# Expert phases of a two-block transformer: each later expert block loaded as two transfers of 1 MB

## The edit

Expert blocks that take the slot of another expert block of the same phase, except the last one of each phase, are loaded in two transfers of 1 MB (rows 0 and 1, then rows 2 and 3; 8 KB on each partition). TensorE raises a new semaphore, `first_halves_used`, with the last matmul of the second row of each block whose slot such a block takes. SyncE waits for it and issues the first transfer, which raises `arrived[s]`, then waits for the whole block as before and issues the second, which raises a new semaphore of the slot, `rest_arrived[s]`. TensorE waits for the first half ahead of a block and for the second ahead of its third row.

```diff
-        place, before, landed = {}, {}, {}
+        place, before, landed, halved = {}, {}, {}, {}
...
-        holder, turns = [None] * SLOTS, [0] * (SLOTS + 3)
+        holder, turns, rest_turns = [None] * SLOTS, [0] * (SLOTS + 3), [0] * SLOTS
...
             landed[name] = 16 * turns[s]
+            gone = before.get(name)
+            if name[0] == "x" and name not in LAST_BLOCKS and gone and gone[0:3] == name[0:3]:
+                rest_turns[s] += 1
+                halved[name] = 16 * rest_turns[s]
         last_job = {}
+        half_gone = [before[name] for name in halved]
...
+        rest_arrived = [flag(f"second_half_in_slot_{s}") for s in range(SLOTS)]
...
-                        yield half, expert_rows(name)
+                        yield half, expert_rows(name), name
+
+                def row_awaited(name, k):
+
+                    if name in halved and k == 2:
+                        eng.wait_ge(rest_arrived[place[name]], halved[name])
+
+                def row_used(name, k, ins):
+
+                    if name in half_gone and k == 1:
+                        ins.then_inc(flag("first_halves_used"), 1)
...
-                    for half, w in blocks_of(e, which):
+                    for half, w, name in blocks_of(e, which):
...
                         for k in range(4):
+                            row_awaited(name, k)
                             for q in range(G):
                                 ins = mm(banks[M * q:M * q + M, which, 0:W], xc[:, 4 * half + k, :],
                                          w[k][:, W * q:W * q + W], start=(half == 0 and k == 0),
                                          stop=(half == 1 and k == 3), skip_group_check=True)
+                            row_used(name, k, ins)
                         ins.then_inc(flag("experts_pe"), 1)
...
-                    for half, w in blocks_of(e, 2):
+                    for half, w, name in blocks_of(e, 2):
...
+                            row_awaited(name, k)
...
+                            row_used(name, k, ins)
                         ins.then_inc(flag("experts_pe"), 1)
...
+                if name in halved:
+                    l, i = name[1:].split("_")
+                    src = t["experts"][int(l), int(i) // 6, int(i) % 6]
+                    s = place[name]
+                    eng.wait_ge(flag("first_halves_used"), half_gone.index(before[name]) + 1)
+                    eng.dma_start(ring[:, s, 0:2 * FF], src[:, 0:2 * FF]).then_inc(arrived[s], 16)
+                    release(name)
+                    eng.dma_start(ring[:, s, 2 * FF:4 * FF], src[:, 2 * FF:4 * FF]).then_inc(rest_arrived[s], 16)
+                    continue
                 release(name)
```

## The program it belongs to

```python
def expert_choice_ffn(h, w_router, w1, w3, w2):
    n_tok, d = h.shape[1], h.shape[2]
    cap = EC_FACTOR * n_tok // N_EXPERTS
    aff = jax.nn.softmax(jnp.einsum('bnd,de->bne', h, w_router).astype(jnp.float32), axis=-1)
    gate, idx = lax.top_k(jnp.swapaxes(aff, 1, 2), cap)
    xs = jax.vmap(lambda hb, ib: hb[ib])(h, idx)
    a = jnp.einsum('becd,edf->becf', xs, w1)
    b = jnp.einsum('becd,edf->becf', xs, w3)
    y = jnp.einsum('becf,efd->becd', jax.nn.silu(a) * b, w2) * gate[..., None].astype(h.dtype)
```

## Baseline

| | |
|---|---|
| median of 3 runs | 1936.23 us (1935.08 to 1941.06) |
| the profiled execution's own time | 1937.56 us |
| its span, first to last instruction | 1935.7 us |
| TensorE busy | 1717.3 us (89%) |
| VectorE busy | 653.4 us (34%) |
| ScalarE busy | 336.6 us (17%) |
| packets of the queue that SyncE feeds | 72.9% of the 16 engines' span |
| read from HBM | 579.78 MB |
| mean granted TensorE clock | 0.963 |

### Its profile

The page is one execution under the profiler, slowest core; times in us unless marked ns, Lnnn a source line. Parts: engine busy times, 40 slices in busy tenths (PEclk is TensorE's granted clock), DMA queues, the critical chain, the costliest instruction groups (busy, mean ns, idle before and its releaser), DMA issues.

```text
span 1935.7 us, 24254 instructions
## 1 busy us (share of the span) xinstructions
PE 1717.3 (89%) x10416; PEld 1067.7 (55%) x10416; DVE 653.4 (34%) x1387; ACT 336.6 (17%) x714; POOL 74.2 (4%) x82
## 2 busy tenths in 40 slices
PE   7999999999999999989988888989999755665787
PEld 5557688888888546453333332347677323232354
DVE  3796145587842146141111111353133000010013
ACT  3301240100101234021101102022232100000101
POOL 0001121000000000000000000000140000000000
PEclk8999999999999999999999999999999888787899
DMA  9689325777653033169999999994435999999996
GB/s 398 275 352 390 136 88 199 287 297 286 269 217 142 1 135 132 44 228 414 428 428 428 428 427 428 427 423 154 155 131 209 427 427 427 427 428 427 427 426 262
DMA packets 43882, 582.40 MB, mean 301 GB/s; under 512 B 4864, under 2 KB 5248, under 8 KB 7936
## 3 DMA queue, kind: packets, MB, share of 16 engines
q1 hardware_dynamic: 43776, 580.85, 72.9%
HBM read 579.78 MB, written 1.05 MB: 300 GB/s over the span
## 4 chain that ended last, share of the span: by engine, by line
PE 57%; DMA 34%; DVE 6%; ACT 1%; issue 1%; SPq 0%; DVEq 0%; POOL 0%; ACTq 0%
PE banks L703 35%; DMA ring<-in_experts_dram 32%; PE banks L1313 7%; PE banks L1360 4%; PE banks L1176 3%; DMA ring<-in_weights_dram 2%; DVE ring L2108 2%; PE banks L987 1%; PE banks L688 1%; PE banks L1033 1%; PE banks L615 1%; DVE small L2538 1%; PE banks L624 1%; PE banks L1056 1%; PE banks L1458 0%
## 5 line engine op out<-in xcount | busy, mean ns | idle before, releaser
L1313 PE MATMUL banks<-ring,arena 128*32 128x256 f32 (+1 forms) x2944 | 375.5, 509 | 131.3 <-DMA ring<-in_experts_dram 131.3
L703 PE MATMUL banks<-hT,ring 128*128 128x256 f32 (+1 forms) x1744 | 394.7, 387 | 3.0 <-ACT hT L1658 1.8
L703 PEld LDWEIGHTS banks<-hT,ring 128*128 128x128 f32 x1744 | 330.0, 190 | 66.2 <-issue 21.2
L1313 PEld LDWEIGHTS banks<-ring,arena 128*32 128x32 f32 (+1 forms) x2944 | 139.6, 131 | 347.3 <-issue 192.4
L2108 DVE SCALAR_TENSOR_TENSOR ring<-ring 128x1024 f32<-128x1024 f32 x192 | 238.6, 1243 | 9.9 <-DMA ring<-in_weights_dram 1.2
L1360 PE MATMUL banks<-ring,arena 128*32 128x256 f32 (+1 forms) x1536 | 186.6, 486 | 36.4 <-DMA ring<-in_experts_dram 36.4
L2767 DVE TENSOR_TENSOR arena<-arena,banks 128x512 f32<-128x512 f32 (+1 forms) x32 | 17.7, 554 | 454.2 <-PE banks L1313 454.2
L703 PE MATMUL banks<-arena,ring 128*128 128x256 f32 (+2 forms) x720 | 150.5, 370 | 3.7 <-POOL arena L2901 1.6
L703 PE MATMUL banks<-ring,hT 128*128 128x512 f32 (+1 forms) x384 | 145.9, 540 | 0.9 <-DMA ring<-in_weights_dram 0.9
L1360 PEld LDWEIGHTS banks<-ring,arena 128*32 128x32 f32 (+1 forms) x1536 | 70.2, 126 | 137.9 <-issue 91.2
L703 PEld LDWEIGHTS banks<-arena,ring 128*128 128x128 f32 (+1 forms) x720 | 130.9, 188 | 23.4 <-POOL arena L2901 2.0
(11 more groups left out here) (337 smaller groups left out, 1262.8 us busy)
## 6 DMA issues: line engine op xcount, KB each, us to landing
ring<-in_experts_dram SPq DMA_DIRECT2D x185, 2048.0 KB, 30.5
ring<-in_weights_dram SPq DMA_DIRECT2D x73, 2048.0 KB, 10.1
ring<-in_weights_dram SPq DMA_DIRECT2D x8, 1408.0 KB, 7.2
arena<-in_experts_dram SPq DMA_DIRECT2D x2, 2048.0 KB, 8.2
ring<-in_experts_dram SPq DMA_DIRECT2D x8, 512.0 KB, 28.9
ring<-in_weights_dram SPq DMA_DIRECT2D x2, 1152.0 KB, 26.6
cT<-in_ctx_dram SPq DMA_DIRECT2D x2, 1024.0 KB, 9.1
ring<-in_weights_dram SPq DMA_DIRECT2D x2, 1024.0 KB, 19.0
```

Of the source, the lines that this page charges most:

```text
L703: ins = mm(dst, a, b, start=(i == 0), stop=(i == len(terms) - 1))
L1313: ins = mm(banks[M * q:M * q + M, which, 0:W], xc[:, 4 * half + k, :], w[k][:, W * q:W * q + W], start=(half == 0 and k == 0), stop=(half ...
```

## Expected

Full DMA engines at 426 to 428 GB/s were taken to bound both expert phases. l = 0 (-1.75 +5.5 -2.4 = +1.35) and l = 1 (-0.9 +5.95 = +5.05) gave +6.4, so 1942.6 us, range 1935.5 to 1949.5.

## Measured

Slower: a run takes 0.53% more time than it did.

The changed kernel has a median of 1947.36 us (1943.47 to 1949.94, 5 runs), the kernel before one of 1936.39 us (1935.08 to 1941.06, 5 runs). The ratio is 1.0053 [1.004, 1.0067]: 11 us slower. The forecast was 1942.6 in 1935.5 to 1949.5, with just over half of the chance (0.51) on clearly slower; the sign and the range held, the size came out 5 us too small. The profiled execution of the changed kernel took 1949.94 us (span 1948.1).

What follows compares the result with a forecast made beforehand.

Steps and rivals of the forecast that it cites:

- The cost in mid-phase: Both expert phases' middles: each halved block costs 0.07 us more, ends 0.035 and 0.085; +5.5 in l = 0, +5.95 in l = 1.
- the quarters' 410 GB/s: Rate while l = 0's last block lands in four 4 KB-row transfers; 0.215 us more per 2 MB, 0.072 per added transfer.
- The cheap cut: Rival for both phases: one more transfer costs under 0.03 us, giving 1933.6 us, counted up to 1939.4; chance 0.24.
- The start of l = 0: Queue filling near 883 us: first half issued 1.8 us earlier, gain 1.75 us, ends 0 and 2.45.
- the 5.0 us of the earlier trace rows: Landing time of a 1 MB transfer on an idle queue, used to put l = 0's first half in at 887.9.
- the expected 0.9 us: Start of l = 1, engines idle until the first block is done: gain 0.9 us, ends 0 and 1.1.
- The end of l = 0: After the last DMA wait, x0_89: only 1.8 us of matmuls follow the landing; gain 2.4 us, ends 1.0 and 2.45.
- The end of l = 1: The last landing sets the end whatever TensorE saves; gain 0, with 0.15 us as the far end.
- Waits and issues: Added TensorE waits and 171 more SyncE issues of 0.33 us cost nothing; issues stall up to 2.5 us each.
- The rival of a line that is too long: Mid-phase: over ten transfers in line cost 0.15 us a block, 415 GB/s or less, 1955.8 us; chance 0.08.
- unhidden starts: Rival: each added transfer's 2.9 us start isn't hidden, 171 times, +496, 2432 us; chance 0.01.
- ends that aren't won: Rival: pairs start badly from idle and l = 0's end waits move only 1 us; +10.5, 1946.7 us; chance 0.1.

Runs made afterwards that it cites:

- after_again: The changed kernel itself, run once more with nothing altered; 1948.16 us, ratio 1.0048 to the kernel before.
- after_third: The changed kernel itself, profiled a third time with nothing altered; 1947.42 us in one run, beside 1937.56 for the kernel before.
- cut_only: Changed kernel without early room and split waits: both 1 MB transfers issued once the whole old block is used up; 1950.15 us, ratio 1.0061.
- no_early_room: Changed kernel with split waits kept, but both transfers issued only once the whole old block is used up; 1946.95 us, ratio 1.0047.
- no_split_wait: Changed kernel with early room kept, but TensorE waits for both halves ahead of a block; 1946.27 us, ratio 1.0048.
- tail_only: Changed kernel with only blocks 93, 88, 89 and 94 of each phase halved; 1935.58 us, ratio 0.9995.
- quarters: cut_only with four transfers of 512 KB for each block, rows of 4 KB; 1978.06 us, ratio 1.0204.
- cut_by_partitions: cut_only with the block cut between partitions 63 and 64: two 1 MB transfers of 64 rows of 16 KB; 2759.71 us, ratio 1.4233.
- wide_tail_72: wide_tail with the joined pairs of l = 1 ended at block 71 instead of 87; 1934.74 us, ratio 0.9978.
- wide_tail: Kernel before with block pairs joined (4 MB, 32 KB rows) from block 30 to 87, plus tail_only's four halved blocks; 1934.81 us, ratio 0.9985.
- apart_one: Whole-block waits, one 2 MB transfer per block with 8 KB rows, halves 1 MB apart in HBM; 1948.31 us, ratio 1.0051.

## Looking back

### Why the prediction was right, and where it was off

**The cost in mid-phase: right, in size too.** 0.07 us a block was taken from the quarters' 410 GB/s in the earlier trace rows divided by three; measured are 0.074 and 0.072. Of the rows that gave 0.035, 0.072 and 0.083, the one with all engines at work was the right one. The 0.035 of the earlier trace rows came from a stretch with a share of 0.49, and the 2.4 us of the earlier trace rows, with an error of 0.1, could not show a difference of 0.04. The cheap cut is refuted by every run that loads all later blocks with rows of 8 KB. What I did not know is now settled: it is the row, not the transfer. From the windows, a packet on one of 16 engines takes 16 times its bytes by the rate: 160 ns for 4 KB (409 GB/s), 311 for 8 KB (421), 613 for 16 KB (427.5, between 427 and 428), 1219 for 32 KB (430). Each step of 4 KB is 151 ns, and about 9 ns remain over for a row of any of these lengths. A halved block has 8 more rows on each engine, 8 times 9 = 72 ns. By the Trainium skill, DMA: Bandwidth & Descriptors, section "Why small descriptors are slow (HBM only)", a packet's fixed overhead is about 3 beats. The estimate that I made from it, 0.028 us a block, is 2.6 times too small here: a fixed time for each packet fits this trace, its size of 3 beats doesn't.

**The start of l = 0: the failed step.** I took 1.75 us for an earlier issue and it gave nothing. SyncE's issues and their landings there, in the changed kernel, and a window:

```profile
886.69 0.33 SPq L1625 DMA_DIRECT2D ring<-in_experts_dram  x1
ring<-in_experts_dram SPq DMA_DIRECT2D x1, 1024.0 KB, 7.0
...
888.40 0.33 SPq L1627 DMA_DIRECT2D ring<-in_experts_dram  x1
ring<-in_experts_dram SPq DMA_DIRECT2D x1, 1024.0 KB, 7.7
...
885.00:890.00 5.00, 5.00 (x26) 1.66 (x24) 0.00 (x0) 1.32 (x4) 0.00 (x0) 1.00 1.00 336
```

The first half was issued 1.7 us ahead of the second, as predicted, but landed after 7.0 us, not 5.0, and the second at 888.40 + 7.7 = 896.1. That is 45.6 us after this phase's first matmul (850.54). In the kernel before the same block landed at 892.4, 45.6 after its own (846.75). In after_again it is 45.5, in after_third even 47.6.

Two things were wrong in the term. First, the 5.0 us of the earlier trace rows are those of a transfer with nothing under way, and here the block ahead was still landing. The kernel before shows it:

```profile
879.05 0.33 SPq L1549 DMA_DIRECT2D ring<-in_experts_dram  x1
ring<-in_experts_dram SPq DMA_DIRECT2D x1, 2048.0 KB, 7.6
```

That block was in at 886.7, 39.9 us after the first matmul, and in the changed kernel no earlier (890.5, 40.0 us after). A whole one behind it can't be in before 886.7 + 4.9 = 891.6 at the full rate. Against 892.4 this leaves 0.8 us to win, not 2.0. Second, the changed kernel didn't get those 0.8 either. In the stretch above, at a share of 1.00 and 336 GB/s, a packet of 8 KB takes 390 ns on the average where it takes 311 in mid-phase. Finer windows, first of the kernel before, then of the changed one, show that the engines are not slow all the time:

```profile
879.00:882.00 3.00, 3.00 (x24) 2.29 (x24) 0.69 (x1) 0.97 (x3) 0.00 (x0) 1.00 0.84 262
882.00:885.00 3.00, 3.00 (x17) 1.01 (x14) 0.00 (x0) 0.54 (x2) 0.00 (x0) 1.00 1.02 437
885.00:888.00 3.00, 3.00 (x17) 1.01 (x14) 0.00 (x0) 0.00 (x0) 0.00 (x0) 1.00 1.01 339
...
885.00:887.00 2.00, 2.00 (x12) 0.67 (x10) 0.00 (x0) 1.32 (x4) 0.00 (x0) 1.00 1.04 283
889.00:891.00 2.00, 2.00 (x12) 0.71 (x10) 0.00 (x0) 0.00 (x0) 0.00 (x0) 1.00 0.92 340
893.00:896.00 3.00, 3.00 (x18) 1.00 (x16) 0.24 (x1) 0.11 (x1) 0.00 (x0) 1.00 1.00 421
```

Here, with one to three transfers in line, the rate is full for some microseconds and falls to 262 to 340 GB/s, at shares of 0.84 to 1.04, for two or three between them. So 370 GB/s at a share of 0.99 in the earlier trace rows was the mean of a poor and a full stretch, and no sign of an almost empty queue. What makes the packets of those stretches longer was not tried. In l = 1, where the engines stood still at 0 GB/s, the expected 0.9 us came (0.6 to 1.0).

**The end of l = 0: right.** 2.4 predicted, 4.82 - 2.43 = 2.4 measured. The wait that the chain names last is the first half's, with 0.66 + 3.79 behind it, and not the second's with 1.8 behind it as I wrote; the 2.4 are the same, since the second half lands 2.5 us behind the first.

**The end of l = 1: right, but something lies behind it.** The last piece of matmuls follows the last landing by 0.7 us in both kernels. The last norm, however, takes longer. The chain and a window of the changed kernel, then the chain of the kernel before, where the granted clock was 1.00:

```profile
1934.10 5.37 PE banks L694 x16
...
1934.00:1937.00 3.00, 2.90 (x7) 2.39 (x8) 1.58 (x5) 2.57 (x4) 0.00 (x0) 0.51 0.03 5
```

```profile
1923.40 3.71 PE banks L688 x16
```

At a granted clock of 0.51, half of full speed (1.2 of 2.4 GHz), the sixteen matmuls take 1.66 us more. Ahead of it TensorE stood idle for 1.8 us, after 1.11 us of the line that combines results (L1285, L1279 in the kernel before), in both kernels. All three traces of the changed kernel have it (5.37, 5.21, 5.39), and no term of the prediction did. Its cause stays open. I first held that it needs early room and split waits together, since cut_only, no_early_room, no_split_wait and tail_only all have 3.71; but quarters and cut_by_partitions, which have neither, show 6.75 and 5.39, wide_tail_72 shows 5.10, while wide_tail, in which the chain up to the last expert matmul is TensorE's own work, has 3.71. How busy TensorE was some 15 us before doesn't sort them, as far as two kernels show: 9.13 of 10 us and then 5.00 of 5 in the changed kernel, 9.29 and 4.83 in no_early_room, at a granted clock of 1.00 in both.

**Waits and issues: right.** 171 more issues and their waits cost nothing that shows. SyncE's issues in mid-phase of the changed kernel:

```profile
1002.97 2.13 SPq L1627 DMA_DIRECT2D ring<-in_experts_dram  x1
1005.14 0.43 SPq L1625 DMA_DIRECT2D ring<-in_experts_dram  x1
1005.62 6.30 SPq L1627 DMA_DIRECT2D ring<-in_experts_dram  x1
```

2.13 us was expected (up to 2.5), the 6.30 was not; the share beside it stays 1.01, so no engine runs dry. The rival of a line that is too long would have shown 415 GB/s or less, and unhidden starts a time of 2432: neither is there.

**The sum.** Predicted: cost +11.5, starts -1.75 and -0.9, ends -2.4 and 0, together +6.4. Measured: cost 5.85 + 6.12 = +12.0, starts 0 and -0.9, end -2.4, norm +1.6, together +10.3. Of the 3.9 us between them 1.75 are the start of l = 0, 1.6 the clock at the end, which no term held, and 0.5 the rate. The rest of the measured 11 lies within its interval, 7.7 to 13. That 1942.6 and the measured time both lie in the range owes something to its width: the start of l = 0 and the piece behind the last landing were each off by more than 1.5 us, both to the slower side. The rival nearest in time, ends that aren't won (1946.7), was not what happened: the end it gave up was won, the start it gave up was lost in l = 0 only.

### What to carry to other kernels

Where a view shows the sixteen engines at a full share and a flat rate, the row length sets the time: here every row of 4 to 32 KB cost about 9 ns beside its bytes, so a phase of 200 MB loses 6 us when 16 KB rows are cut to 8 KB, and gains some 2 with 32 KB while TensorE can keep up. Cut a transfer only where something waits for its first part, at the last blocks ahead of an end, and leave the middle whole or join it. Before an earlier issue is given a price, look at when the transfer ahead of it lands, and at the DMA share beside a low rate. Here the block ahead left 0.8 us to win, the share beside 370 GB/s was 0.99, and the earlier issue bought nothing that shows.

### What the runs showed of the hardware beyond that

**Transfers for 64 partitions run at half the rate.** The page of cut_by_partitions, bytes moved in 40 slices:

```profile
GB/s 358 329 346 107 167 287 303 244 207 1 158 62 190 214 212 213 215 215 217 215 217 218 220 221 303 152 129 193 213 215 217 217 217 218 219 219 219 221 221 169
```

Two transfers, one for the lower and one for the upper 64 partitions, follow each other at 212 to 221 GB/s, and the window shows 211 at a share of 1.00: a row of 16 KB takes 16 times 16384 by 215 GB/s = 1.22 us instead of 0.61. The Trainium skill, SBUF — State Buffer, section "Door 1: The DMA port swizzle (why `[64,N]` ≈ `[32,N]`)", gives the reason: bandwidth goes by how many of the 16 ports a transfer's partitions reach, and either half of the partitions reaches eight. This trace agrees, at 215 of 427 GB/s. If such a block is cut at all, then along its rows and not by partitions.

**Issues stall by the rows under way, as far as six kernels show.** An issue of SyncE that takes 0.33 us with six whole blocks in line takes 2.13 to 2.14 in the changed kernel, and now and then 6.3 to 6.9, with ten to twelve transfers of 1 MB in line. The number of transfers doesn't sort the kernels. Here is an issue of apart_one, which has five or six in line, each of 256 rows, then one of cut_by_partitions, which has eleven to thirteen, each of 64 rows:

```profile
1004.64 2.44 SPq L1631 DMA_DIRECT2D ring<-in_experts_dram  x1
...
1008.88 0.60 SPq L1625 DMA_DIRECT2D ring<-in_experts_dram  x1
```

Times the rows of each, some 770 rows in line go with short issues (the kernel before, cut_by_partitions) and some 1300 to 1700 with longer ones (changed, cut_only, apart_one, and quarters with mostly 1.08 us). No run varies this alone. On an engine that has nothing else to do the stalls cost nothing that shows.

**The granted clock at the end differs between kernels whose code there is the same.** The same sixteen matmuls of the last norm took 3.71 us in eight kernels and 5.10 to 6.75 in four others, up to 3 us of the whole time. Each kernel has one trace, but the changed one has three and all are long. What decides it stays open.
